# A hybrid diffusion layer on eight cores: the Sample half's S5 outputs made between the token groups of the prompts' second MLP product

**Trace summary.** One profiled execution on the slowest core, in us unless ns is written; L12 is line 12 of the kernel. 1 busy time (PEld: TensorE's weight loads), 2 busy tenths in 40 slices (PEclk: granted clock), 3 DMA queues, 4 the chain that ended last, 5 costly groups with the idle time before them and its releaser, 6 DMA issues.

```text
span 1405.6 us, 20492 instructions; the slowest of 8 cores (1389.6 to 1405.6 us)
## 1 busy us (share of the span) xinstructions
PE 1064.3 (76%) x6666; PEld 552.4 (39%) x6666; DVE 812.2 (58%) x1492; ACT 466.9 (33%) x666; POOL 307.2 (22%) x356
## 2 busy tenths in 40 slices
PE   0377358476799697669988996659999229999994
PEld 0344244265444343334433444524443124444442
DVE  7893677730466979757777409213364973342356
ACT  4365476252433121367762000222211144430000
POOL 2553747903102500000030200310050000023000
PEclk9998579755799899789998997579999669999997
DMA  8846664999585368535453437688515415446315
GB/s 201 176 125 184 148 160 97 191 205 257 161 173 102 77 132 212 131 118 140 81 104 92 90 61 217 188 229 177 103 35 131 112 68 147 78 76 149 61 31 90
DMA packets 84072, 186.50 MB, mean 133 GB/s; under 512 B 40128, under 2 KB 46080, under 8 KB 75520
## 3 DMA queue, kind: packets, MB, share of 16 engines
q0 software_dynamic: 17344, 78.43, 32.0%
q1 hardware_dynamic: 57376, 91.11, 22.6%
q10 hardware_dynamic: 9248, 15.67, 3.2%
HBM read 219.29 MB, written 40.08 MB: 185 GB/s over the span
## 4 chain that ended last, share of the span: by engine, by line
PE 53%; DVE 24%; issue 9%; DMA 7%; ACT 3%; SPq 2%; DVEq 1%; ACTq 1%; POOL 0%; POOLq 0%
PE psum L772 28%; PE psum L1059 11%; PE psum L985 4%; PE psum L1050 4%; DMA s5wP<-u 2%; PE psum L766 2%; SPq L452 2%; DVE T1S L1634 2%; DVE lnsJ L1403 2%; DVE xj L1423 1%; DVE xj L1421 1%; DVE xj L1694 1%; DVE lnsJ L1404 1%; DVE psum L1580 1%; DMA v<-Yg 1%
## 5 line engine op out<-in xcount | busy, mean ns | idle before, releaser
L772 PE MATMUL psum<-h2T,wring 128*128 128x512 bf16 x1024 | 221.6, 379 | 0.3 <-ACT h2T L1094 0.3
L1059 PE MATMUL psum<-wring,hid 128*128 128x512 bf16 x768 | 169.8, 385 | 12.4 <-DVE hid L1724 12.4
L772 PEld LDWEIGHTS psum<-h2T,wring 128*128 128x128 bf16 x1024 | 100.1, 98 | 121.1 <-issue 1.2
L1724 DVE TENSOR_TENSOR hid<-rl 128x512 bf16<-128x512 f32 x80 | 72.8, 918 | 86.3 <-ACT rl L1365 86.3
L1365 ACT ACTIVATE rl<-psum,bias 128x512 f32<-128x512 f32 x128 | 87.4, 686 | 93.2 <-PE psum L772 87.8
L1059 PEld LDWEIGHTS psum<-wring,hid 128*128 128x128 bf16 x768 | 75.9, 99 | 106.3 <-issue 18.4
L641 POOL DMA_DIRECT2D wring<-w x32 | 17.0, 531 | 457.6 <-PE psum L772 294.3
L772 PE MATMUL psum<-hTP,wring 128*128 128x512 bf16 x384 | 94.9, 396 | 5.1 <-DVE vgT L1654 2.4
L1740 DVE TENSOR_TENSOR rl<-psum,gate 128x512 f32<-128x512 f32 x32 | 22.0, 688 | 119.4 <-PE psum L1059 82.7
L1082 ACT ACTIVATE lnsA<-lnsA,epsT 128x1 f32<-128x1 f32 x32 | 8.7, 292 | 230.0 <-DVE lnsA L1406 228.9
L985 PE MATMUL psum<-vT,wring 128*128 128x512 bf16 x256 | 59.4, 397 | 18.4 <-DMA vT<-v 18.4
(11 more groups left out here) (210 smaller groups left out, 1997.9 us busy)
## 6 DMA issues: line engine op xcount, KB each, us to landing
wring<-w POOLq DMA_DIRECT2D x32, 1024.0 KB, 9.8
wring<-w_ada POOLq DMA_DIRECT2D x12, 1024.0 KB, 15.6
xsl<-xin SPq DMA_DIRECT2D x16, 512.0 KB, 9.2
xj<-xin SPq DMA_DIRECT2D x128, 64.0 KB, 3.5
x1s<-xj SPq DMA_DIRECT2D x16, 512.0 KB, 3.0
xf<-x1s SPq DMA_DIRECT2D x16, 512.0 KB, 8.6
yout<-xf SPq DMA_DIRECT2D x128, 64.0 KB, 2.0
wy<-WYb ACTq DMA_DIRECT2D x16, 256.0 KB, 3.3
```

The costliest lines, as they stand in the source:

```text
L772: t = e.matmul(b[:], lhsT=wv[:, k, cols], rhs=rhs[:, k, ts], start=(k == 0), stop=(k == nk - 1))
L1059: t = e.matmul(b[:], lhsT=hid[:, 8 * ks + k, tb * 128:(tb + 1) * 128], rhs=wv[:, k, :], start=(ks == 0 and k == 0), stop=(ks == 3 and k == 7))
L1724: e.tensor_tensor(out=hid[:, m, th * 512:(th + 1) * 512], in0=r[:], in1=r[:], op=ALU.mult).then_inc(hid_made, 1)
```

**Starting point.**

| What | Value |
|---|---|
| time, median of 3 runs | 1405.93 us (1405.44 to 1507.98) |
| the profiled execution's own time | 1406.67 us |
| its span | 1405.6 us (core 1, the slowest; the cores span 1389.6 to 1405.6) |
| TensorE busy, share of the span | 1064.3 us, 76% |
| VectorE, ScalarE, GpSimd busy | 58%, 33%, 22% |
| chain that ended last | TensorE 53%, VectorE 24%, issue 9%, DMA 7%, ScalarE 3% |
| one half of a last layer norm's affine on VectorE (L1421, L1423) | 1.28 us |
| one half of its statistics (L1403, L1404) | 0.69, 0.68 us |
| one gating product of glu on VectorE (L1654) | 690 ns |
| TensorE's waits for `s5wS`, two, between the prompts' w2 and the Sample's glu | 18.3 us |
| TensorE's wait for `vT`, one, before the Sample's glu | 18.4 us |
| granted clock from 770 to 800 us, within the prompts' w2 | 1.00 |
| the Sample's first half of w2 | from 1274.45 us, for 57.10 us |
| last scan states copied by ScalarE (L1076) | from 771.42 us, for 1.09 us |

**Reference program.**

```python
def token_mixer(h, s0_f, s0_b, grid_w, lp):
    z = h @ lp['w_in'] + lp['b_in']
    u_a, u_b = z[..., :D_S5], z[..., D_S5:D_S5 + D_POOL]      # 1024, 512 wide
    g_a, g_b = ...                                            # two gates, 1024 each
    y_f, sf = s5_direction(u_a, s0_f, ...)                    # diagonal scan, both directions
    y_b, sb = s5_direction(u_a, s0_b, ...)
    v = jax.nn.gelu(y_f + y_b)
    v = v * jax.nn.sigmoid(v @ lp['w_glu'] + lp['b_glu'])
    ya = v @ lp['w_proj_a']
    yb = pool_mix(u_b, ...) @ lp['w_proj_b']
    merged = jax.nn.sigmoid(g_a) * ya + jax.nn.sigmoid(g_b) * yb
    return merged @ lp['w_out'] + lp['b_out'], sf, sb

def trunk_layer(x, mod, s0_f, s0_b, grid_w, lp):
    h = layer_norm(x) * (1.0 + mod[:, 1]) + mod[:, 0]
    tm, sf, sb = token_mixer(h, s0_f, s0_b, grid_w, lp)
    x = layer_norm(DEEPNORM_ALPHA * x + mod[:, 2] * tm, lp['ln1_g'], lp['ln1_b'])
    h2 = layer_norm(x) * (1.0 + mod[:, 4]) + mod[:, 3]
    f = jnp.square(jax.nn.relu(h2 @ lp['w_mlp1'] + lp['b_mlp1'])) @ lp['w_mlp2'] + lp['b_mlp2']
    x = layer_norm(DEEPNORM_ALPHA * x + mod[:, 5] * f, lp['ln2_g'], lp['ln2_b'])
    return x, sf, sb
```

**Patch.** w2 goes over the token tiles in two groups of four instead of eight at once, in the prompts' half and in the first column half of the Sample's. Each half of the output columns so takes 8 steps (group, then quarter of the inner dimension), for the prompts 16 in all, numbered 0 to 15. A weight tile in the ring is released after its second group. After each of the steps 5 to 12 of the prompts' w2 one block of `y(1)` is made; there w2 keeps six PSUM banks and `y` gets two. The block's tables have one buffer instead of four, and the gelu's output one instead of two, both outside `hid`. The loads of `vT` begin once a quarter of `hid` is free (after step 12): even blocks from SyncE's list as before, odd ones from ScalarE's instead of GpSimd's. The last layer norm of the prompts' tiles 4 to 7 moves into the loop of the Sample's glu, on VectorE and ScalarE. Some semaphores of early loads are merged, and the weight loads rotate over 13 semaphores instead of 10; these lines are left out below.

```diff
+Y_AT = 5
...
-        if hf == 1:
-            use("Y", 1, 0, 16)
         use("glu", hf, 0, 16)
         for w in range(4):
             use("proj", hf, 16 * w, 16 * w + 16)
...
         if hf == 0:
             use("gt", 0, 1, 2)
         use("w1", hf, 0, 64)
-        use("w2", hf, 0, 16)
+        if hf == 0:
+            for step in range(16):
+                banks, turn = (0, 1, 2, 3, 4, 5), step
+                if step % 4 == 0:
+                    use("w2", 0, step, step + 4)
+                if Y_AT <= step < Y_AT + 8:
+                    banks, turn = (6, 7), 0
+                    use("Y", 1, 2 * (step - Y_AT), 2 * (step - Y_AT) + 2)
+            banks, turn = (0, 1, 2, 3, 4, 5, 6, 7), 6
+        else:
+            use("w2", hf, 0, 16)
...
+    YgS = mp.nc.alloc_sbuf_tensor_at("YgS", [128, 8, 128], BF16, offset=mp.at - 2048)
...
-           [mp.put("s5wS%d" % i, [128, 4, 8, 128], BF16, at(32 + 8 * i)) for i in range(4)]]
+           [mp.put("s5wS", [128, 4, 8, 128], BF16, at(108))]]
...
-    Yg = [[mp.put("Yg%d_%d" % (hf, i), [128, 8, 128], BF16, at((56, 64)[hf] + 2 * i)) for i in range(2)] for hf in range(2)]
+    Yg = [[mp.put("YgP%d" % i, [128, 8, 128], BF16, at(56 + 2 * i)) for i in range(2)], [YgS]]
...
         def load_y(hf, gb):
-            if gb >= 4:
-                e.wait_ge(*full_at("Y", hf, 2 * (gb - 4) + 1))
-            sw, s = s5w[hf][gb % 4], s5w_in[gb % 4]
+            before = gb - (4 if hf == 0 else 1)
+            if before >= 0:
+                e.wait_ge(*full_at("Y", hf, 2 * before + 1))
+            sw, s = (s5w[0][gb % 4], s5w_in[gb % 4]) if hf == 0 else (s5w[1][0], s5w_in[0])
...
             if hf == 1:
+                e.wait_ge(kept_s, 32)
+                e.wait_ge(w0_out, 16)
+                for gb in range(8):
+                    load_y(1, gb)
+                e.wait_ge(w2_tile, 4)
+                for gb in range(0, 8, 2):
+                    load_v(1, gb)
+                e.wait_ge(w2_tile, 5)
+                ld(hTr[1][:], dr.hs, hs_in)
                 e.wait_ge(*full_at("w2", 0, 15))
-                for gb in range(4):
-                    load_y(1, gb)
-                for gb in range(8):
-                    if gb + 4 < 8:
-                        load_y(1, gb + 4)
-                    if gb % 2 == 1:
-                        load_v(1, gb - 1)
+                ld(pbT2[:], dr.pbs, pbs_in)
                 e.wait_ge(*full_at("Y", 1, 15))
-                ld(hTr[1][:], dr.hs, hs_in)
-                ld(pbT2[:], dr.pbs, pbs_in)
                 load_gate(1, 1, gb1[1], gb1_in)
...
-        add_bias(0, xf, gb2, 1, g2_in, 32, xa2_made, 0, 4)
-        load_to(tile_no[1, "pa", 1] + 1)
-        for gb in range(1, 8, 2):
-            load_v(1, gb)
+            if i == tile_no[0, "w2", 4]:
+                add_bias(0, xf, gb2, 1, g2_in, 32, xa2_made, 0, 4)
...
-        def y(hf):
+        def y(hf, lo, hi):
             e.wait_ge(*((kept_p, 8) if hf == 0 else (kept_s, 32)))
             if hf == 0:
                 e.wait_ge(w0_in, 1024)
                 e.wait_ge(scan_p, 128)
-            for gb in range(8):
-                sw = s5w[hf][gb % 4]
-                e.wait_ge(s5w_in[gb % 4], 32 * (gb // 4 + 1) if hf == 0 else 128 + 48 * (gb // 4 + 1))
+            for gb in range(lo, hi):
+                sw = s5w[hf][gb % 4 if hf == 0 else 0]
+                e.wait_ge(*((s5w_in[gb % 4], 32 * (gb // 4 + 1)) if hf == 0 else (s5w_in[0], 128 + 48 * (gb + 1))))
...
-            if hf == 1:
-                y(1)
-            e.wait_ge(v_in, 512 * (hf + 1))
-            e.wait_ge(v_in_q, 512 * (hf + 1))
+            e.wait_ge(v_in, (512, 512 + 1024)[hf])
+            e.wait_ge(v_in_q, 512)
...
-                for ks in range(4):
-                    e.wait_ge(*weight_in((hf, "w2", 4 * w + ks)))
-                    wv = weight_view((hf, "w2", 4 * w + ks))
-                    for tb in range(8):
-                        b = fill("w2", hf, 8 * w + tb) if ks == 0 else bank("w2", hf, 8 * w + tb)
-                        for k in range(8):
-                            t = e.matmul(b[:], lhsT=hid[:, 8 * ks + k, tb * 128:(tb + 1) * 128], rhs=wv[:, k, :], start=(ks == 0 and k == 0), stop=(ks == 3 and k == 7))
-                        if ks == 3:
-                            filled(t, "w2", hf, 8 * w + tb)
-                    if ks < 3:
-                        t.then_inc(w2_tile, 1)
+                for grp in range(2):
+                    for ks in range(4):
+                        if grp == 0:
+                            e.wait_ge(*weight_in((hf, "w2", 4 * w + ks)))
+                        wv = weight_view((hf, "w2", 4 * w + ks))
+                        for tb in range(4 * grp, 4 * grp + 4):
+                            b = fill("w2", hf, 8 * w + tb) if ks == 0 else bank("w2", hf, 8 * w + tb)
+                            for k in range(8):
+                                t = e.matmul(b[:], lhsT=hid[:, 8 * ks + k, tb * 128:(tb + 1) * 128], rhs=wv[:, k, :], start=(ks == 0 and k == 0), stop=(ks == 3 and k == 7))
+                            if ks == 3:
+                                filled(t, "w2", hf, 8 * w + tb)
+                        if grp == 1 and ks < 3:
+                            t.then_inc(w2_tile, 1)
+                        step = 8 * w + 4 * grp + ks
+                        if hf == 0 and Y_AT <= step < Y_AT + 8:
+                            y(1, step - Y_AT, step - Y_AT + 1)
...
+        def load_v(hf, gb):
+            e.wait_ge(v_out[gb % 2], 16 * (4 * hf + gb // 2 + 1))
+            v = dr.v[hf, gb].rearrange("(j h) g n -> g h j n", h=16)
+            for gl in range(8):
+                e.dma_start(out=vT[hf][16 * gl:16 * gl + 16, gb, :].rearrange("p (j n) -> p j n", j=8), in_=v[gl]).then_inc(v_in, 16)
+        def y(hf, lo=0, hi=8):
+            for gb in range(lo, hi):
+                before = gb - len(Yg[hf])
+                if before >= 0:
+                    e.wait_ge(v_out[before % 2], 16 * (4 * hf + before // 2 + 1))
+                Yt = Yg[hf][gb % len(Yg[hf])]
                 for g4 in range(2):
                     b = got("Y", hf, 2 * gb + g4)
-                    evicted(e.activation(out=Yg[hf][gb % 2][:, 4 * g4:4 * g4 + 4, :].rearrange("p a b -> p (a b)"), in_=b[:], func=AF.Gelu_apprx_tanh),
+                    evicted(e.activation(out=Yt[:, 4 * g4:4 * g4 + 4, :].rearrange("p a b -> p (a b)"), in_=b[:], func=AF.Gelu_apprx_tanh),
                             "Y", hf, 2 * gb + g4)
                 for g4 in range(2):
                     e.wait_ge(*free_at("Y", hf, 2 * gb + g4))
-                e.dma_start(out=dr.v[hf, gb], in_=Yg[hf][gb % 2][:]).then_inc(v_out[gb % 2], 16)
+                e.dma_start(out=dr.v[hf, gb], in_=Yt[:]).then_inc(v_out[gb % 2], 16)
...
+                if hf == 1 and it in (2, 4, 7, 10):
+                    sd("F", 0, 4 + (2, 4, 7, 10).index(it))
...
-            for s in range(8):
-                sd("F", hf, s)
+            if hf == 0:
+                y(1, 0, 7)
+                sd("F", 0, 0)
+                sd("F", 0, 1)
+                y(1, 7, 8)
+                sd("F", 0, 2)
+                sd("F", 0, 3)
+                e.wait_ge(w2_tile, 4)
+                for gb in range(1, 8, 2):
+                    load_v(1, gb)
+            else:
+                for s in range(8):
+                    sd("F", 1, s)
...
+        def last_tiles(it):
+            for tb, at_ in ((4, 0), (5, 2), (6, 5), (7, 8)):
+                if it == at_:
+                    e.wait_ge(f_step, 16)
+                    stats("F", 0, tb, xf[0][tb])
+            for tb, at_ in ((4, 2), (5, 5), (6, 8), (7, 11)):
+                if it == at_:
+                    scales("F", 0, tb)
+            for tb, at_ in ((4, 4), (5, 7), (6, 10), (7, 13)):
+                if it == at_:
+                    last_affine(0, tb)
...
+                if hf == 1:
+                    last_tiles(it)
...
-                    if w == 1:
+                    if w == 1 and (hf == 1 or tb < 4):
```

More of the change, by code:

```diff
@@ L17 @@
 ZB = 4
-NWSEM = 10
+NWSEM = 13
+Y_AT = 5
 NXA = 8
@@ L373, in build_program @@
     wy_out, k_out, v_out = [sems(n, 2) for n in ("wy_out", "k_out", "v_out")]
-    lam_in, bmat_in, cmat_in, small_in, bub_in, ident_in, identb_in, band_in, cvec_in, st_in = [
-        sem(n + "_in") for n in ("lam", "bmat", "cmat", "small", "bub", "ident", "identb", "band", "cvec", "st")]
+    lam_bub_st_in, bmat_in, cmat_in, small_in, ident_in, identb_band_in, cvec_in = [
+        sem(n + "_in") for n in ("lam_bub_st", "bmat", "cmat", "small", "ident", "identb_band", "cvec")]
     w0_in, w0_out, v_in, v_in_q, hs_out, hs_in, pbs_out, pbs_in, ns_out, gates_out, g1_in, gb1_in, g2_in, ln1_in, ln2_in = [
@@ L488, in load_v @@
                 ld(vT[hf][16 * gl:16 * gl + 16, gb, :].rearrange("p (j n) -> p j n", j=8), v[gl], v_in)
-        ld(lam[:], dr.lam, lam_in)
+        ld(lam[:], dr.lam, lam_bub_st_in)
         ld(cT[:], dr.cvec, cvec_in)
@@ L511, in sp @@
             load_x(q)
```

(35 more changed lines are left out.)

**Estimate beforehand.** The kernel was taken to run in series here, with TensorE owning the 73.7 us between the prompts' w2 and the Sample's glu. 73.7 - 18 - 11 - 4 - 4 - 4 = 33 us gave 1373 us, 8 times in 10 between 1360 and 1387.

**Effect.** Slower: a run takes 0.83% more time than it did.

The changed kernel took 1417.51 us (median of 4 runs, 1416.10 to 1418.69), against 1405.87 us for the kernel before beside it: a ratio of 1.0083, with a 95% interval of 1.0064 to 1.0103. It became 0.8% slower.

What follows compares the result with a forecast made beforehand.

Steps and rivals of the forecast that it cites:

- What was to be removed: Between the prompts' w2 and the Sample's glu: all 73.7 us leave the path, 36.7 of waits and 37 of S5 blocks.
- The loads of vT start three steps (21 us) before w2 ends and leave a wait of about 4: Before the Sample's glu: vT's loads begin 21 us before the prompts' w2 ends, so about 4 us of waiting remains.
- At full clock about 18 us: Inside the prompts' w2: the eight S5 blocks come back at about 18 us, estimated as half of 37.
- 1 to 2 us of stall in each, 11 in all: Inside the prompts' w2: with one table buffer, each block stalls 1 to 2 us for its 1 MB load, 11 in all.
- Four layer norm tails in glu, about 4 us: Sample's glu: VectorE's four tails (16 us) beside 11 us of gating products, against 30.5 us of matmuls, cost about 4 us.
- The Sample's w2, about 4 us: Sample's w2: weight tiles are held longer, so a 9.7 us load issued at 1324 ends past 1331.39, costing about 4 us.
- The named way to no gain: Table loads of 12 us: seven stalls of 5 us, a vT wait of 15, 10 lost in the Sample's w2; about 1400.

**Why the prediction was wrong.**

The forecast was 33 us less, 1373 us; measured were 12 us more, 1417.51 against 1405.87. The main cause: the loads of `vT` (the gelu's outputs read back for the Sample's glu) ran at the same time as seven weight loads, 3.5 MB of row loads (`hTr`, `pbTS`, `gb`) and the stores of the prompts' output behind these, and TensorE waited 34.6 us for them in the mean of the cores. With the weights, rows and stores held back until `vT` was complete, this wait was 0.0 us and the ratio to the kernel before fell from 1.0083 to 0.9877.

**What was to be removed: right.** The 74 us (18 of waits for tables, 18 for `vT`, 37 of S5 blocks) between the prompts' w2 and the Sample's glu were the place, and the S5 blocks left it.

**"The loads of vT start three steps (21 us) before w2 ends and leave a wait of about 4": this step failed, by 30.6 us.** It gave `vT` these 21 us and named nothing else that the change lets go in them. Two things were overlooked. Weight tiles are released only after the second token group, so the seven loads from glu's second tile to proj's second `pa`, issued at 814 to 856 us before, when no `vT` was under way, came at 874 to 898. (That the release alone makes them late is read from the code and the times of issue; no run changed it.) And nothing put `vT` ahead of them: in GpSimd's old list these seven stood ahead of its half of `vT` too, and only their early release had kept the two apart. From 873 to 903 us the weights' queue then used 59.8% of the DMA engines' time and the queues with `vT` 30.4%. The rows, issued at 902 to 907 us, and the stores behind them met the rest. With the weights alone held back the mean wait was 6.6 us, with the rows and stores alone 15.6, with all of them 0.0. With ScalarE's half of `vT` put back into GpSimd's list, ahead of the weights, and nothing else changed, it was 2.3 us and the time 1385.81 us. ScalarE's list as such is not slow: with the other traffic gone its 32 issues took 15 us in place of 33.

The DMA engines were nearly full. `vT` with the last gelu block's store took 10.3 us of all 16 engines; 0.90 and 0.87 of the two 30 us windows from 873 to 933 us are 53 us of their time. What TensorE waited for shared the engines with what could wait. The Trainium skill, page "DMA: Bandwidth & Descriptors", section "Queues, rings and completion order", says that each DMA engine serves its queues in turn, a packet at a time. The trace agrees in what it can show: all three queues moved data from 873 to 903 us (59.8%, 16.5% and 13.9% of the engines' time); in which order they were served no run here shows. The same page, section "Issuing engines are not separate DMA queues", says that DMAs begun from several engines share the same 16 DMA engines. The trace agrees: ScalarE's pieces of `vT` took 13.4 us to land (median) beside what the other engines had issued and 2.3 without it.

**"At full clock about 18 us" for the eight blocks: mis-sized.** It was half of the 37 us that the blocks took at clock 0.50 of 2.4 GHz. A block took 2.84 us at clock 1.00 (843.61 to 846.45) and 4.87 at 0.50 (804.29 to 809.16): 0.58, not half, so eight are 22.7. And the granted clock fell behind the two long waits for tables: it was 0.50 and 0.57 over the two blocks there, and the w2 steps after them took 7.57 and 8.25 us instead of 6.85. In all w2 grew by 41.1 us, where 29 had been named for blocks and stalls.

**"1 to 2 us of stall in each, 11 in all" for the blocks' tables: right in sum, not in shape.** TensorE waited 9.4 us for tables in the mean of the cores; on the slowest these were 9.44, 3.92 and 0.21 us, and none for the others. The two long ones follow weight loads issued at 795.40 and 817.61 us. That weights caused them is read from the order of the two alone and was not tested.

**Four layer norm tails in glu, about 4 us: right.** Glu grew by 2.7 us, and TensorE's gap between glu and proj with it, from 2.5 to 2.9 us on the eight cores to 5.2 to 5.7. In both kernels proj starts about 1 us after VectorE's last gating product, which now has the tails ahead of it.

**The Sample's w2, about 4 us: right in kind.** Its own terms, a load issued at 1324 that takes 9.7 us against a start at 1331.39, give 2.3 and not 4. Measured, the last weight tile was issued at 1335.54 us, 49 us into the stage as forecast, TensorE waited 1.46 us for it, and the first column half grew by 2.1 us.

**The named way to no gain** (slow table loads, a longer wait for `vT`, a longer Sample's w2) had the right kind in the wait for `vT`, but gave it 15 us. Its sum was wrong as well: 35 us of stalls in place of 11, 15 in place of 4 and 10 in place of 4 add 41 to 1373, which is 1414 and not "about 1400". That 1414 lies near the measured 1417.5 is luck, for the stalls came to 9.4 us.

Forecast and measurement lie 44.5 us apart: 30.6 in the wait for `vT`, 12 in w2, as above, and small terms. With the contention gone, some 17 to 19 us of the 33 are there. The growth of proj and out, 3.4 us together, was not followed up.

**What to carry to other kernels.**

Before work is moved into a gap, list every transfer that the move releases into the same stretch, with its bytes, and see which of them the next stage needs first. What kept two kinds of loads apart can be the time at which their buffers come free, and not an order in a list: then a later release is enough to let them collide. A transfer that the next stage waits for should be issued ahead of prefetches, or the prefetches should wait for it: one wait in each of two lists brought the ratio from 1.0083 down to 0.9877 here, and `vT` placed ahead of the weights in GpSimd's list brought it to 0.9865. And where weights are released by groups, see when the last group frees them.

**What was not expected of the hardware.**

The time to issue a transfer grew with the other traffic on the DMA engines: the same instruction, 32 KB of `vT` from ScalarE's list, took 0.31 to 0.89 us with little other traffic and up to 4.66 us beside the weights and rows, so that the list fell behind by 17.6 us at its last issue. And a TensorE block of 40 matmuls, each with a weight load and 128 columns, gained only a factor of 1.71 (4.87 to 2.84 us) between clock 0.50 and 1.00.
